# Two sets of stage semaphores in turn: the clear of one set runs beside the next stage, and one of two engine barriers at each stage's end is left out

**Profiler page.** The page is one execution under the profiler, slowest core; times in us unless marked ns, Lnnn a source line. Parts: engine busy times, 40 slices in busy tenths (PEclk is TensorE's granted clock), DMA queues, the critical chain, the costliest instruction groups (busy, mean ns, idle before and its releaser), DMA issues. The chain is left out here.

```text
span 2465.3 us, 28097 instructions
## 1 busy us (share of the span) xinstructions
PE 2138.4 (87%) x10720; PEld 1430.1 (58%) x10720; DVE 1440.7 (58%) x2438; ACT 583.9 (24%) x991; POOL 460.7 (19%) x400
## 2 busy tenths in 40 slices
PE   7788898978997777777788898999998967899998
PEld 6578897555552222222257785666767855656584
DVE  5355563446888888565573565433756586433394
ACT  1311101112111111000011222333641151233372
POOL 1032100112444433434212001000101031000000
PEclk9799999999999999999998799999999978899999
DMA  5720554437999999999857002999995512499997
GB/s 211 280 103 1 207 205 142 163 120 309 394 421 421 421 421 421 421 422 416 351 182 242 1 1 80 366 370 364 396 388 187 201 73 70 160 361 371 370 415 278
DMA packets 142433, 661.13 MB, mean 268 GB/s; under 512 B 15496, under 2 KB 20256, under 8 KB 97084
## 3 DMA queue, kind: packets, MB, share of 16 engines
q1 hardware_dynamic: 94012, 354.09, 37.7%
q0 software_dynamic: 46336, 302.08, 30.2%
q10 hardware_dynamic: 1952, 3.18, 0.4%
HBM read 642.46 MB, written 16.85 MB: 267 GB/s over the span
## 5 line engine op out<-in xcount | busy, mean ns | idle before, releaser
L1605 PE MATMUL psum<-peer_uv_rows,peer_weight_diagonal 128*128 128x512 f32 x932 | 453.1, 615 | 107.2 <-DVE peer_weight_diagonal L1731 106.9
L1605 PEld LDWEIGHTS psum<-peer_uv_rows,peer_weight_diagonal 128*128 128x128 f32 x932 | 162.0, 190 | 388.9 <-DVE peer_weight_diagonal L1731 262.9
L1738 DVE SCALAR_TENSOR_TENSOR peer_uv_rows<-peer_uv_rows,peer_x 128x1024 f32<-128x1024 f32 x233 | 285.6, 1226 | 142.0 <-DMA peer_uv_rows<-peer_uv,peer_index 139.9
L1559 POOL DMA_INDIRECT peer_uv_rows<-peer_uv,peer_index x233 | 243.9, 1047 | 385.1 <-PE psum L1605 330.1
L144 DVE TENSOR_TENSOR moe_weight_parts<-weight_ring,moe_weight_parts 128x2048 fp32r<-128x2048 f32 x80 | 182.6, 2291 | 169.3 <-ACT moe_weight_parts L2622 168.7
L1638 ACT ACTIVATE peer_gelu<-peer_dots 128x1 f32<-128x1 f32 x256 | 51.5, 202 | 546.5 <-DVE peer_uv_rows L1738 495.9
L2622 ACT ACTIVATE moe_weight_parts<-weight_ring 128x2048 fp32r<-128x2048 f32 x80 | 152.1, 1912 | 43.5 <-DMA weight_ring<-moe_w 29.0
L144 POOL TENSOR_TENSOR project_x_parts<-h_t,project_x_parts 128x1024 fp32r<-128x1024 f32 x16 | 54.3, 3411 | 532.5 <-ACT project_x_parts L627 532.5
L150 PE MATMUL psum<-moe_weight_parts,moe_block_x_parts 128*128 128x512 f32 x352 | 143.8, 408 | 11.5 <-DVE moe_weight_parts L144 6.4
L144 DVE TENSOR_TENSOR project_weight_parts<-weight_ring,project_weight_parts 128x2048 fp32r<-128x2048 f32 (+2 forms) x60 | 146.0, 2433 | 2.1
L152 PE MATMUL psum<-moe_weight_parts,moe_block_x_parts 128*128 128x512 f32 x352 | 140.4, 399 | 0.0
(11 more groups left out here) (561 smaller groups left out, 3910.3 us busy)
## 6 DMA issues: line engine op xcount, KB each, us to landing
weight_ring<-moe_w SPq DMA_DIRECT2D x76, 2048.0 KB, 10.1
weight_ring<-ada_w SPq DMA_DIRECT2D x24, 2048.0 KB, 9.3
moe_weight_ring_end<-moe_w SPq DMA_DIRECT2D x20, 2048.0 KB, 13.0
weight_ring<-w_in SPq DMA_DIRECT2D x17, 2048.0 KB, 8.4
weight_ring<-hgrn_w_in SPq DMA_DIRECT2D x8, 2048.0 KB, 9.3
moe_results<-moe_block_out POOLq DMA_DIRECT2D x26, 512.0 KB, 10.6
weight_ring<-nsa_w_in SPq DMA_DIRECT2D x5, 2048.0 KB, 8.8
weight_ring<-peer_wq SPq DMA_DIRECT2D x4, 2048.0 KB, 9.5
```

The costliest lines, as they stand in the source:

```text
L1559: nc.gpsimd.indirect_dma_start(buffer(t), None, S.dram["peer_uv"], bass.IndirectOffsetOnAxis(ap=experts[:, t:t + 1], axis=0)).then_inc(row ...
L1605: last = nc.tensor.matmul(S.ps[:, 2 * a + c, :], diag[:, t % 4, :], v_rows(t)[:, c * BANK:(c + 1) * BANK], start=(i == 0), stop=(i == PICK ...
L1738: nc.vector.scalar_tensor_tensor(u_rows(t), u_rows(t), 1.0, x2[:, t // PICKS, :], ALU.mult, ALU.mult, accum_out=dots[:, t:t + 1]).then_inc ...
```

**Timings so far.**

- time, median of 3 runs: 2466.44 us (2463.13 to 2468.61)
- the profiled execution's own time: 2466.97 us
- its span: 2465.3 us
- mean granted TensorE clock: 0.954 of full speed
- busy: PE, DVE, ACT, POOL: 2138.4, 1440.7, 583.9, 460.7 us
- DMA, mean over the span: 268 GB/s

**Reference program.**

```python
def first_block(x, norm_mix, w_in, ...):
    h = x
    for layer in range(DEPTH):                      # DEPTH = 1
        xn = rmsnorm(h, norm_mix[layer])
        ... = split_columns(xn @ w_in[layer], IN_WIDTHS)
        o_dn = deltanet_branch(dq, dk, dv, dz, da, db, ...)
        o_da = dilated_attention_branch(aq, ak, av, rel_bias)
        merged = (jax.nn.sigmoid(gate_dn) * (o_dn @ w_branch_dn[layer])
                  + jax.nn.sigmoid(gate_da) * (o_da @ w_branch_da[layer]))
        h = h + merged @ w_out[layer]
        h = h + peer_ffn(rmsnorm(h, norm_ffn[layer]), peer_wq[layer], peer_sub_keys[layer],
                         peer_u[layer], peer_v[layer])
    return rmsnorm(h, norm_final)

def second_block(x, c, ada_w, ...):
    ...
    for layer in range(DEPTH_2):                    # DEPTH_2 = 2
        ...
        h = rms_norm(x, norm_g[layer, 0]) * (1.0 + scale[:, None, :]) + shift[:, None, :]
        if layer % N_MIXERS == 0:
            y = nsa_mixer(h, ...)
        else:
            y = hgrn2_mixer(h, ...)
        x = x + gate[:, None, :] * y
        ...
        y = hier_moe(h, moe_router_group[layer], moe_router_expert[layer], ...)
        x = x + gate[:, None, :] * y
    return x
```

**Change tried.** Stages are numbered as they are made. Stages of odd number take their semaphores from number 180 up, those of even number from 116 up, so that a stage's numbers are not those of the stage behind it. The clear by GpSimd stays; the meeting of all engines after it is taken out. A semaphore that lives across two stages of the NSA mixer gets the fixed number 115, below both sets.

```diff
+SEM_BANKS = (116, 180)
+
+
 class Stage:
 
     number = 0
@@
         Stage.number += 1
         self.S, self.nc, self.name, self.ctx, self.sems = S, S.nc, f"{name}{Stage.number}", ExitStack(), []
+        self.first_sem = SEM_BANKS[Stage.number % 2]
@@
     def sem(self, name):
-        s = self.nc.alloc_semaphore(f"{self.name}_{name}")
+        s = self.nc.alloc_semaphore(f"{self.name}_{name}", num=self.first_sem + len(self.sems))
         self.sems.append(s)
         return s
@@
         if kind is None:
             if self.sems:
                 self.nc.clear_and_free_semaphores(self.sems)
-                self.nc.all_engine_barrier()
             self.ctx.close()
@@
-        hank_in = ctx.enter_context(nc.semaphore("nsa_hankel_in"))
+        hank_in = ctx.enter_context(nc.semaphore("nsa_hankel_in", num=SEM_BANKS[0] - 1))
         nsa_prepare(S, x, qT, kT, kcT, VC, hank, hank_in)
```

**Forecast.** Bound at 34 stage ends by GpSimd's drain (73 ns), clear (88 ns) and the second meeting, while nobody computes. 34 x 0.45 = 15.3 us, less 2 us, gives 13.3 us saved: 2453 us, 8 in 10 between 2446 and 2462.

**After the run.** The kernel now needs 0.55% less time.

The changed kernel takes 2452.06 us (median of 12 runs, 2446.89 to 2460.0) against 2467.14 us before (12 runs, 2459.5 to 2474.46). The ratio is 0.9945 with a 95% interval of 0.9928 to 0.9961, which is 13.6 us less (9.6 to 17.8 us). The ratio is that of the runs' means, 2452.92 to 2466.60 us; the two medians lie 15.1 us apart. The prediction was 2453 us.

A forecast was written before the change was run, and what follows sets the result against it.

The forecast's parts named there:

- The step from the rows to 0.45 us for each boundary: At the 34 stage ends, four engines start about 0.4 to 0.5 us earlier without the second meeting: 34 x 0.45 = 15.3 us.
- The 2 us taken off for stages with busy DMA: In PEER and the expert stretches, DMA 0.83 to 0.90 busy, earlier starts may only wait longer for data: 2 us lost.
- The step that carried the forecast: Most stages open with a chain of short dependent steps, so time saved at the start moves their end: 15.3 us.
- the strongest way to no gain: Behind the first meeting, engines need time for their next program, hidden by the second: stays 2465 us; within 0.2%, chance 0.12.
- GpSimd keeps its drain and clear, and seldom has a stage's first work: At each stage end GpSimd still spends 0.16 us on drain and clear, but seldom has the next stage's first work.

**Why the prediction was right, and where its terms were off.**

**The main cause.** At the end of each of 34 stages the kernel before let all engines meet twice, with GpSimd's clear of the stage's semaphores between the meetings. No engine computed from the release of the first meeting to the release of the second. These gaps sum to 17.05 us in the trace of before, and the change takes them out: 2467.14 us became 2452.06 us, ratio 0.9945 (0.9928 to 0.9961). With the meeting alone put back, and the two sets of semaphore numbers kept, the gaps summed to 17.05 us again and the kernel took 2466.77 us, ratio 1.0012 (0.9997 to 1.0028). With a third meeting at each end the gaps grew by 11.74 us and the time by 11.8 us (7.4 to 16.3 us). So the gain is the length of the gaps. Not all of a gap is the meeting: the third meetings, which have no clear ahead of them, took 0.332 us each, or 11.3 us for 34, and by that measure the other 5.8 us of the 17.05 us come with what GpSimd does ahead of the meeting, above all its drain and clear, which are still there and now run beside the next stage.

The split of each profiled span into these gaps and the rest:

| kernel | gaps, us | rest of the span, us |
|---|---|---|
| before | 17.05 | 2448.28 |
| after | 0 | 2447.43 |
| after, meeting put back | 17.05 | 2450.13 |
| before, with a third meeting | 28.79 | 2448.40 |
| after, 20 meetings ahead of three stages | 22.46 | 2445.23 |

The rest of the span stays within 5 us whatever is done to the gaps, and does not follow them.

**The step from the rows to 0.45 us for each boundary was somewhat short.** The prediction read 0.4 us at the first boundary and 0.7 us at the last, took 0.45 us for all, and had 34 x 0.45 = 15.3 us. The gaps are 0.50 us on average, 17.05 us in all. Their median is 0.46 us, near the 0.45 us taken; what the sum lacked is in nine gaps of more than 0.5 us. The long ones are made by GpSimd: at the end of the first expert stage its clear took 307 ns instead of the median 88, and the gap was 0.74 us; at the end of stage 14, two stages ahead of PEER, GpSimd's clear was done in 88 ns, but its drain in the second meeting began some 0.33 us later and took 182 ns, and the gap was 0.92 us (what held the drain is not shown). These rows are of line 224 at the end of the first expert stage, and of line 225 near 545 us, in the kernel before (ns min/median/max, first and last start):

```profile
L224 POOLq EVENT_SEMAPHORE_RANGE_CLEAR  x1: 307/307/307, 1861.1 to 1861.1; - x1
...
L225 POOLq DRAIN  x2: 34/108/182, 544.7 to 552.9; - x2
```

A long clear held all five engines before; now it holds GpSimd alone: behind the clear of 305 ns at the end of the first expert stage in the kernel after, SyncE starts 0.11 us behind the release. The long clears belong to their stages: at each boundary the clear takes the same time within 3 ns in all five traces. The one row with the spread of all clears (44/88/307) had told that some gaps are longer, and a sum by the median misses them.

**The 2 us taken off for stages with busy DMA were not shown.** The prediction held that an earlier start of PEER and of the expert stages, where the DMA engines are busy 0.89 to 0.97 of the time, may be lost to longer waits for data, and that the three stretches with busy DMA (500 to 1270, 1480 to 1850 and 2120 to 2465 us) hold few boundaries. They hold 13 of the 34, with 6.64 us of the gaps; but right ahead of PEER and the two expert stages stand three gaps, of 1.38 us in all, less than the 2 us taken off. With 20 meetings put ahead of these three stages alone, 22.46 us of gaps in all, the kernel took 2471.44 us, 22.4 us more than without them by the ratios: nothing of them was visibly given back. A smaller loss than the interval, of a microsecond or two, is still possible. So the two terms, one 1.75 us too small and one 2 us off for nothing that was shown, moved the forecast the same way, to 13.3 us less (2453 us), and the measured 13.6 us (9.6 to 17.8) does not tell 13.3 from 17.05. That the median lies 1 us from the forecast is partly luck. The step that carried the forecast, that time saved at a stage's start moves the stage's end, held: with the gaps taken out, put back or made longer, the rest of the span stayed within 5 us.

**That the engines need time for their next program, the strongest way to no gain, did not happen.** If the second meeting had hidden such a time, the first work would start as late as before. In the trace of after, the first instruction of every stage (of whichever engine is first) starts 0.11 to 0.16 us behind the release of the first meeting; before it was 0.52 us or more. At the boundary near 80 us VectorE's idle time fell from 0.78 to 0.33 us.

**That GpSimd keeps its drain and clear, and seldom has a stage's first work, was seen.** Behind four of the boundaries it has work in the first half microsecond. There it starts later than the others: in the convolution stage its memset begins at 79.12 us, behind ScalarE's 78.91 and VectorE's 78.94, since its drain and clear come first. That is still earlier behind the first release (0.34 us) than before (0.58 us), so GpSimd too gained 0.24 us there.

**What single stages did is not the change's.** Stage by stage the two traces differ beside the gaps, by up to 2.6 us shorter and up to 2.2 us longer in the kernel after, and in the two that gained most the granted clock was higher after. One of them, 32 matmuls of a projection, in the kernel before and after (stretches: from and to, length, busy PE, PEld, DVE, ACT, POOL, PEclk, DMA share, GB/s):

```profile
424.40:441.10 16.70, 15.67 (x32) 6.59 (x32) 1.38 (x2) 1.19 (x2) 0.00 (x0) 0.90 0.00 1
```

```profile
421.30:436.30 15.00, 13.97 (x32) 6.00 (x32) 1.38 (x2) 1.19 (x2) 0.00 (x0) 1.00 0.00 1
```

The granted clock was 0.90 in one execution and 1.00 in the other. With the meeting put back the stage took 15.02 us too, so the 1.7 us are no effect of the meeting. This is why 17.9 us between two spans must not be read as the gain: the runs' ratio says 13.6 us with an interval, the sum of the gaps 17.05 us, and the two agree within it.

The Trainium skill, in "Trainium Architecture — The Big Picture", section "Inside one NeuronCore", says that each engine has its own instruction stream and that the engines synchronize only through semaphores. The traces agree: with no second meeting, SyncE, ScalarE and VectorE had begun the next stage (at 78.89, 78.91 and 78.94 us) before GpSimd began the clear for the last one (79.0 us).

**What to carry to other kernels.**

A meeting of all engines that only protects the reuse of semaphores can go if the next stage counts on other numbers and the meeting after that still comes before their reuse; here two sets in turn were enough. Its price is read in the trace from the release of one meeting to the release of the next, summed over all instances and not by a median, because one slow engine (here GpSimd's clear, 44 to 307 ns) is paid for by all. To learn whether such a gap is on the path, double it: if the time grows by the added gaps, as here by 11.8 us (7.4 to 16.3 us) for 11.74 us, taking it out gives them back.

**What the runs showed of the hardware that was not expected.**

A meeting of five idle engines directly behind another took 0.332 us on average (0.325 to 0.372), although each drain in it took 7 to 40 ns and each semaphore instruction 17 to 51 ns. GpSimd's clear of one range of semaphores took from 44 to 307 ns, at each boundary the same within 3 ns in all five traces. The first instruction of a stage came 0.11 to 0.16 us behind the meeting's release, at stages of very different size.
